# One core: a two-layer hybrid decoder step, with 64-row TensorE operands of the delta-rule recurrence laid side by side and the RG-LRU gate product moved behind the Gram products

## What was changed

In `squares`, levels 1 to 4, N and its transpose stand side by side for each unit, and one 64x128 operand is multiplied by itself: one matmul for each unit and half, where there were two of 64x64; two of the four blocks of the result are used. In the state chain, `kap` and `rti`, both parts of G24, and `bkT` and G3T become the halves of 64x128 loaded operands: `right_side` also starts the outputs, `next_state` also ends them, and `outputs` is gone. VectorE and ScalarE copy in more, smaller instructions. The gate product L566 moves behind the Gram products and the seventh of the eight parts of the q projection.

```diff
@@ -236,17 +236,18 @@
         Ex = cx
-        NW = W1[:, 0:2, :].rearrange("p w (u c) -> p w u c", c=CH)
-        kap, rti = KR[:, :, 0, :], KR[:, :, 1, :]
+        NW = W1[:, 0:2, :].rearrange("p a b -> p (a b)").rearrange("p (u w c) -> p u w c", w=2, c=CH)
+        half = [slice(0, HD), slice(HD, P)]
+        kap, rti = ([KR[r, :, w if i == 0 else 1 - w, :] for i, r in enumerate(half)] for w in range(2))
         bti, kti = BK[:, :, 0, :], BK[:, :, 1, :]
-        half = [slice(0, HD), slice(HD, P)]
         av, kkv, kmod, tmp = (W2[:, k, :] for k in range(4))
-        bkT = W2[:, 0:2, :].rearrange("p w (u c) -> p w u c", c=HD)
+        bG = W2[:, 0:2, :].rearrange("p a b -> p (a b)").rearrange("p (u w c) -> p u w c", w=2, c=CH)
+        btU, G3T = ([bG[r, :, w if i == 0 else 1 - w, :] for i, r in enumerate(half)] for w in range(2))
+        ktU = W2[:, 2, :].rearrange("p (u c) -> p u c", c=HD)
...
         G24 = G[:, 0, :].rearrange("p (u w c) -> p u w c", u=U, w=2)
-        G3T = G[:, 1, 0:256].rearrange("p (u c) -> p u c", c=CH)
         xr = G[:, 0:2, :].rearrange("p a b -> p (a b)")
@@ -560,11 +561,6 @@
                     fill(G0, H, C_Q, 512, range(0, 6))
-                    pe.wait_ge(s["conv_ready"], DONE(n))
-                    pe.wait_ge(s["a_ready"], DONE(n))
-                    for k in range(4):
-                        last = mm(M2[:, P * k:P * k + P], gatew[:, k, :], lu[:, k % 2, :], start=True, stop=True)
-                    last.then_inc(s["lru_mm"], 1)
@@ -580,19 +576,26 @@
                     for u in range(U):
-                        for r, m in zip(half, (M0, M1)):
-                            last = mm(m[r, 256 + CH * u:256 + CH * u + CH], kap[r, u, :], bti[r, u, :], start=True,
+                        for i, (r, m) in enumerate(zip(half, (M0, M1))):
+                            last = mm(m[r, 256 + CH * u:256 + CH * u + CH], kap[i][:, u, :], bti[r, u, :], start=True,
                                       stop=True)
                     last.then_inc(s["gA_mm"], 1)
-                    fill(G0, H, C_Q, 512, range(6, KC)).then_inc(s["q_mm"], 1)
+                    fill(G0, H, C_Q, 512, range(6, 7))
+                    pe.wait_ge(s["conv_ready"], DONE(n))
+                    for k in range(4):
+                        last = mm(M2[:, P * k:P * k + P], gatew[:, k, :], lu[:, k % 2, :], start=True, stop=True)
+                    last.then_inc(s["lru_mm"], 1)
+                    fill(G0, H, C_Q, 512, range(7, KC)).then_inc(s["q_mm"], 1)
...
                         pe.sem_inc(L["settled"], 1)
-                        for w in range(0 if level < 5 else 1, 2):
-                            for u in range(U):
-                                for r, m in zip(half, (M0, M1)):
-                                    last = mm(m[r, 256 * w + CH * u:256 * w + CH * u + CH],
-                                              NW[r, 1 - w, u, :], NW[r, w, u, :], start=True, stop=True)
+                        for u in range(U):
+                            for r, m in zip(half, (M0, M1)):
+                                if level < 5:
+                                    last = mm(m[:, P * u:P * u + P], NW[r, u, :, :], NW[r, u, :, :], start=True, stop=True)
+                                else:
+                                    last = mm(m[r, 256 + CH * u:256 + CH * u + CH], NW[r, u, 0, :], NW[r, u, 1, :],
+                                              start=True, stop=True)
                         last.then_inc(s["inv_mm"], 1)
@@ -604,7 +607,7 @@
                             for r, m in zip(half, HB):
-                                last = mm(m[r, 256 + CH * u:256 + CH * u + CH], NW[r, 1, u, :], Q[r, u, :],
+                                last = mm(m[r, 256 + CH * u:256 + CH * u + CH], NW[r, u, 1, :], Q[r, u, :],
                                           start=True, stop=True)
@@ -668,15 +671,20 @@
+                    def column(p, m):
+                        return 256 + HD * (NCH * p + m)
+
                     def right_side(m):
...
                         for p in range(PAIRS):
-                            u = NCH * p + m
+                            u, c = NCH * p + m, column(p, m)
                             for r, o in zip(half, HB):
-                                mm(o[r, HD * p:HD * p + HD], kap[r, u, :], prev[r, p, :], start=True, stop=False)
+                                mm(o[:, c:c + HD], KR[r, u, :, :], prev[r, p, :], start=p == 0, stop=False,
+                                   skip_group_check=True)
                             for r, o in zip(half, HB):
-                                last = mm(o[r, HD * p:HD * p + HD], G24[r, u, 0, :], Vst[r, u, :], start=False, stop=True)
+                                last = mm(o[:, c:c + HD], G24[r, u, :, :], Vst[r, u, :], start=False, stop=True,
+                                          skip_group_check=True)
                         last.then_inc(s["rh_mm"], 1)
@@ -693,25 +701,13 @@
                         for p in range(PAIRS):
-                            u = NCH * p + m
-                            c = slice(P + HD * p, P + HD * p + HD)
+                            u, c = NCH * p + m, column(p, m)
                             for r, o in zip(half, HB):
-                                mm(o[r, c], bkT[r, 0, u, :], Ub[r, p, :], start=True, stop=False)
+                                mm(o[:, c:c + HD], bG[r, u, :, :], Ub[r, p, :], start=False, stop=False,
+                                   skip_group_check=True)
                             for r, o in zip(half, HB):
-                                mm(o[r, c], bkT[r, 1, u, :], Vst[r, u, :], start=False, stop=True)
-
-                    def outputs(m):
-
-                        prev = S[:, m % 2]
-                        for p in range(PAIRS):
-                            u = NCH * p + m
-                            c = slice(256 + HD * u, 256 + HD * u + HD)
-                            for r, o in zip(half, HB):
-                                mm(o[r, c], rti[r, u, :], prev[r, p, :], start=True, stop=False)
-                            for r, o in zip(half, HB):
-                                mm(o[r, c], G3T[r, u, :], Ub[r, p, :], start=False, stop=False)
-                            for r, o in zip(half, HB):
-                                last = mm(o[r, c], G24[r, u, 1, :], Vst[r, u, :], start=False, stop=True)
+                                last = mm(o[r, c:c + HD], ktU[r, u, :], Vst[r, u, :], start=False, stop=True,
+                                          skip_group_check=True)
                         return last
@@ -728,8 +724,7 @@
                     gates(1)
-                    next_state(0)
-                    outputs(0).then_inc(s["s_mm"], 1)
+                    next_state(0).then_inc(s["s_mm"], 1)
                     gates(2)
@@ -738,8 +733,7 @@
                     probs(1, M0, M1).then_inc(s["pT1_mm"], 1)
-                    next_state(1)
-                    outputs(1).then_inc(s["y_mm"], 1)
+                    next_state(1).then_inc(s["y_mm"], 1)
                     pe.wait_ge(s["pT0_act"], DONE(n))
@@ -993,15 +987,19 @@
                             act.wait_ge(s["q_mm5"], STEP(n, level - 1, 5))
-                        w = 0 if level < 5 else 1
-                        A(NW[half[0], w:], M0[half[0], 256 * w:512].rearrange("p (w u c) -> p w u c", u=U, c=CH),
-                          ACT.Copy).then_inc(s["inv_act"], 1)
+                        if level < 5:
+                            sq = M0[:, :].rearrange("p (u w c) -> p u w c", w=2, c=CH)
+                            A(NW[half[0], :, 0, :], sq[half[1], :, 0, :], ACT.Copy)
+                            last = A(NW[half[0], :, 1, :], sq[half[0], :, 1, :], ACT.Copy)
+                        else:
+                            last = A(NW[half[0], :, 1, :], M0[half[0], 256:512].rearrange("p (u c) -> p u c", c=CH), ACT.Copy)
+                        last.then_inc(s["inv_act"], 1)
                     power(1)
...
                     btm = M3[:, :].rearrange("p (u r c) -> p u r c", r=2, c=HD)
-                    for w in range(2):
-                        for r in range(2):
-                            last = A(bkT[half[r], w, :, :], btm[half[w], :, r, :], ACT.Copy)
+                    for r in range(2):
+                        A(btU[r], btm[half[0], :, r, :], ACT.Copy)
+                        last = A(ktU[half[r]], btm[half[1], :, r, :], ACT.Copy)
                     last.then_inc(s["bt_out"], 1)
@@ -1305,10 +1303,13 @@
                     dve.wait_ge(s["exps_ready"], DONE(m))
-                    tt(kap, v4(kkv), v4(Ex), ALU.mult)
+                    for i, r in enumerate(half):
+                        tt(kap[i], v4(kkv[r]), v4(Ex[r]), ALU.mult)
                     tt(bti, v4(av), v4(Em), ALU.mult)
                     tt(kti, v4(kmod), v4(Em), ALU.mult)
-                    tt(rti, v4(xsr), v4(Ep[:, :]), ALU.mult).then_inc(s["bd_ready"], 1)
+                    for i, r in enumerate(half):
```

(48 more changed lines are left out.)

## The program it belongs to

```python
def wkv_step(s, inp):                    # group B, one token
    r, w, k, v, kk, a = inp
    sa = jnp.einsum("bhvk,bhk->bhv", s, -kk)
    s = s * w[:, :, None, :] + sa[..., None] * (kk * a)[:, :, None, :] + v[..., None] * k[:, :, None, :]
    return s, jnp.einsum("bhvk,bhk->bhv", s, r)
...
# group C: the gate products of rglru_mix
    gr = jax.nn.sigmoid((jnp.einsum("btnd,nde->btne", ub, lp["lru_gate_a_w"]).reshape(bsz, t, C_WIDTH)
                         + lp["lru_gate_a_b"]).astype(f32))
    gi = jax.nn.sigmoid((jnp.einsum("btnd,nde->btne", ub, lp["lru_gate_x_w"]).reshape(bsz, t, C_WIDTH)
                         + lp["lru_gate_x_b"]).astype(f32))
...
def hybrid_layer(x, c, pos0, k_buf, v_buf, shift_prev, wkv0, conv_buf, h0, lp):
    h = rmsnorm(x, lp["norm_pre"]) * (1.0 + scale_m[:, None]) + shift_m[:, None]
    proj = h @ lp["w_in"]
...
    y = jnp.concatenate([ya, yb, yc], axis=-1) @ lp["w_out"]
    x = x + gate_m[:, None] * rmsnorm(y, lp["norm_post"])
```

## Baseline

| | |
|---|---|
| measured, median of three | 2918.71 us |
| the profiled execution, its own time | 2916.38 us |
| its span in the trace | 2914.6 us |
| TensorE matmuls busy | 2777.3 us (95%), 27476 records |
| TensorE weight loads busy | 2168.5 us (74%) |
| VectorE busy | 1720.8 us (59%) |
| ScalarE busy | 1258.9 us (43%) |
| chain that ended last | TensorE 72%, issue 15%, VectorE 7% |

### One profiled run, no edit

One profiled execution on the slowest core, in us unless ns is written; L12 is line 12 of the kernel. 1 busy time (PEld: TensorE's weight loads), 2 busy tenths in 40 slices (PEclk: granted clock), 3 DMA queues, 4 the chain that ended last, 5 costly groups with the idle time before them and its releaser, 6 DMA issues.

```text
span 2914.6 us, 68057 instructions
## 1 busy us (share of the span) xinstructions
PE 2777.3 (95%) x27476; PEld 2168.5 (74%) x27476; DVE 1720.8 (59%) x4645; ACT 1258.9 (43%) x2898; POOL 254.6 (9%) x357
## 2 busy tenths in 40 slices
PE   6999999999999999998769999999999999999977
PEld 5777777788877777785458777777878877777753
DVE  2666666666666666665416666666656666666654
ACT  1454444444444444443215444444544554444432
POOL 0100011110110001100001100011101101011000
PEclk7999999999999999999769999999999999999997
DMA  9100000000000000000660000000000000000001
GB/s 373 67 24 17 24 17 24 24 16 24 24 24 21 19 17 23 24 16 17 211 238 17 24 18 22 16 24 24 22 18 24 24 24 16 24 16 23 16 18 33
DMA packets 51131, 119.98 MB, mean 41 GB/s; under 512 B 13296, under 2 KB 22640, under 8 KB 50544
## 3 DMA queue, kind: packets, MB, share of 16 engines
q1 hardware_dynamic: 50064, 114.37, 11.2%
q10 hardware_dynamic: 736, 0.87, 0.1%
HBM read 96.83 MB, written 18.41 MB: 40 GB/s over the span
## 4 chain that ended last, share of the span: by engine, by line
PE 72%; issue 15%; DVE 7%; DMA 2%; POOL 1%; SPq 1%; ACT 1%; POOLq 0%; DVEq 0%; ACTq 0%
PE G L457 26%; PE M L770 10%; PE G L452 7%; PE M L594 5%; PE M L448 4%; PE M L607 3%; PE G L463 2%; PE G L667 2%; PE M L452 2%; DMA RB<-in_w_mod 1%; PE G L448 1%; PE M L580 1%; PE M L646 1%; PE M L566 1%; PE M L677 1%
## 5 line engine op out<-in xcount | busy, mean ns | idle before, releaser
L457 PE MATMUL G<-hT,w_in 128*128 128x128 f32 x8192 | 1009.5, 280 | 3.3 <-issue 3.3
L457 PEld LDWEIGHTS G<-hT,w_in 128*128 128x128 f32 x8192 | 956.0, 193 | 55.7 <-issue 42.2
L770 PE MATMUL M<-w_out,yT 128*128 128x512 f32 x1024 | 453.0, 596 | 6.1 <-DVE yT L1513 6.1
L770 PEld LDWEIGHTS M<-w_out,yT 128*128 128x128 f32 x1024 | 193.4, 191 | 225.5 <-issue 223.9
L452 PE MATMUL G<-w_in,hT 128*128 128x512 f32 (+1 forms) x1024 | 290.7, 437 | 0.0
L452 PEld LDWEIGHTS G<-w_in,hT 128*128 128x128 f32 x1024 | 149.4, 191 | 94.0 <-issue 91.8
L1375 DVE TENSOR_TENSOR Q<-Q,M 64x256 f32<-64x256 f32 x320 | 133.8, 418 | 125.8 <-PE M L607 122.6
L594 PEld LDWEIGHTS M<-W 64*64 64x64 f32 x4608 | 147.5, 135 | 24.3 <-issue 24.3
L1162 POOL TENSOR_TENSOR RA<-RA,small 128x1024 f32<-128x1024 f32 x32 | 60.6, 1893 | 1200.7 <-DVE small L1427 1200.7
L594 PE MATMUL M<-W 64*64 64x64 f32 x4608 | 162.5, 219 | 0.0
L1035 ACT ACTIVATE RA<-RA,small 128x256 f32<-128x256 f32 x256 | 125.8, 492 | 0.0
(11 more groups left out here) (397 smaller groups left out, 4360.5 us busy)
## 6 DMA issues: line engine op xcount, KB each, us to landing
w_in<-in_w_in SPq DMA_DIRECT2D x8, 2048.0 KB, 16.5
RA<-in_w_mod SPq DMA_DIRECT2D x16, 512.0 KB, 7.1
W<-in_w_mod SPq DMA_DIRECT2D x16, 512.0 KB, 8.0
xa<-in_x_prompt SPq DMA_DIRECT2D x16, 512.0 KB, 3.4
w_out<-in_w_out SPq DMA_DIRECT2D x2, 4096.0 KB, 18.3
G<-in_x_prompt SPq DMA_DIRECT2D x16, 512.0 KB, 3.4
x_mid<-RA SPq DMA_DIRECT2D x16, 512.0 KB, 2.7
xa<-x_mid SPq DMA_DIRECT2D x16, 512.0 KB, 3.4
```

Of the source, the lines that this page charges most:

```text
L457: last = mm(out[0:width, :], Win[:, k, col:col + width], H[:, k, :], start=k == 0, stop=k == KC - 1)
L770: last = mm(o[:, :], yT[:, k, :], Wout[:, k, 512 * h:512 * h + 512], start=k == 0, stop=k == KC - 1)
```

## Expected

TensorE's own matmuls were taken to bound the tiles. Squares 8 us more, state chain 6 less and the moved gate product 10 less summed to about 8 us less: 2911 us, range 2890 to 2924.

## Measured

Slower: a run takes 0.98% more time than it did.

The changed kernel takes 2947.51 us (median of four runs, 2944.86 to 2952.17) against 2919.81 us of the kernel before beside it: ratio 1.0098, 95% interval 1.0085 to 1.011. It is 27.7 us slower, where 8 us faster was forecast.

What follows compares the result with a forecast made beforehand.

Steps and rivals of the forecast that it cites:

- What bounds the kernel: In the tiles: TensorE, its matmuls busy for 95% of the span, so its own matmul list and few waits count.
- A loaded operand of 128 columns isn't cheaper for having few moving columns: State chain: two loads of a matmul take 0.232 us, so right_side goes from 0.53 to 0.93 us, 0.40 more.
- Then next_state is two wide and two narrow pairs, 0.73 us, 0.59 less: State chain, one chunk: next_state with outputs falls from 1.32 us by 0.59, a wide pair costing 0.23 us.
- halving the gain of the chain to 6 us: State chain: of 12 us net gain only half counted, as part of the 1.32 us is a fixed start that stays.
- 0.06 us more a level: Squares: eight 64x128 matmuls take 1.09 us against 1.03 for sixteen 64x64; over 4 levels and 32 tiles 8 us more.
- The moved gate product, 10 us less: Gate product behind the Grams: loses its wait for the convolution, 10.2 us over the kernel.
- The feared other side: Split copies and masks end behind the 2 us projections; TensorE waits 0.5 us a tile, 16 us: 2927 us; slower 0.12.

## Afterwards

### Why the prediction was wrong

The change makes the kernel 27.7 us slower because TensorE, which bounds every tile, spends 1.22 us more on its own matmuls in each of 32 tiles, 39 us, of which the moved gate product gives back about 10. Below, a wide product is one with 64 rows and a loaded operand of 128 columns, a narrow one has 64 columns, and a pair is two such products on the two halves of the partitions. The main cause is the changes of width: each change between wide and narrow neighbours costs TensorE about 0.14 us in the state chain (right side, solution and next state of each chunk of 64 tokens), and 0.09 us between multiply and squares. The wide products themselves save nothing to set against it, since a wide pair takes twice as long as a narrow one (0.23 against 0.12 us). In one chunk of the state chain the three changes inside the new next state come to about 0.42 us (an estimate, 3 x 0.14), and the chunk's stages grew by 0.375 us.

- **What bounds the kernel: right.** TensorE's own list of matmuls sets the time. Its busy time grew by 44.5 us, with 13% fewer records.
- **"A loaded operand of 128 columns isn't cheaper for having few moving columns": right.** The right side, whose four narrow pairs became four wide ones, was to grow by 0.40 us per chunk and grew by 0.43 (0.61 to 1.04). With the moving columns of three of its four pairs doubled it took 1.09 us, so the load sets it. The Trainium skill, "TensorE: Matmul & The Clock Gate", section "LDWEIGHTS (loading the stationary operand)", says that a load's time goes by its columns, not by its rows. The trace agrees: sixteen loads of 128 rows and 128 columns go at 0.116 us each, and a wide pair with 64 rows, two loads on each half, follows at 0.23 us, against 0.12 for a narrow pair.
- **"Then next_state is two wide and two narrow pairs, 0.73 us, 0.59 less": this step failed.** The next state with the outputs was to shrink from 1.32 us by 0.59, and took 1.26, 0.055 less. The sum had a price for the width of each product and none for going from one width to the other; halving the gain of the chain to 6 us was for another reason, a fixed start. In the timeline of the changed kernel a wide pair ahead of a narrow one lasts 0.37 us instead of 0.23, and a narrow one ahead of a wide one 0.26 instead of 0.12. With the same products in the order wide, wide, narrow, narrow the stage took 0.97 us, and the kernel 2929.88 us. That is 17.6 us less than the changed kernel (15.7, if each is set against the kernel before as measured beside it), for two changes fewer in each of 64 chunks: 0.12 to 0.14 us a change, and 0.14 by the stage. The Trainium skill, "TensorEngine Tiling (Array Packing)", section "Key Properties", says that changing the tiling mode, not just the tile, drains TensorE. The trace and the reordered kernel agree that the change of shape is paid for, at about 0.14 us; that it is a drain, no run here shows. Instead of a net gain of 6 us, the state chain's stages give 0.75 us a tile, 24 us of loss (2 x 0.43 less 2 x 0.055); with the state chain changed alone the kernel took 2949.09 us, 31.2 more than the kernel before.
- **Squares, "0.06 us more a level": the right direction, mis-sized.** The multiply and the squares behind it together grew by 0.15 us at levels 2 to 4. The squares' own 0.06 was right, but the multiply, whose loaded operand stayed narrow, now stands in front of wide products and hands over 0.09 us later. With the squares changed alone the kernel took 2936.35 us, 18.5 more, where 8 us were forecast.
- **The moved gate product, 10 us less: right.** With it alone the kernel took 2905.31 us, 12.6 less, and the wait for the convolution is gone from the trace.
- **The feared other side, copies that end too late and cost 0.5 us a tile, 16 us: hardly.** No new wait stands in the tiles of the changed kernel. The wait for Q ahead of the first right side grew from 6.9 to 9.4 us in all tiles together; the rest of the loss comes from matmuls. With the chain changed alone the wait for the convolution was 15.3 instead of 10.2 us, for which the smaller VectorE instructions ahead of it are the likely, untested reason.

The three parts, each changed alone, add up to 37 us (18.5 + 31.2 - 12.6), 9 more than the whole change. The wait for the convolution explains 5 of them: it is longer with the chain alone and gone in the whole. The other 4 stay open.

In the state chain the forecast took fewer matmuls for a gain. But the columns that are loaded stayed the same (in the state chain of one chunk, 14 narrow pairs against 6 wide and 2 narrow ones, 14 x 64 columns either way), and what was new, the changes of width, had no row in the sum. It could have been read ahead: in the trace of the kernel before, eight narrow pairs of the squares hand over to the next product, of 128 rows and 128 columns, after 1.03 us, though pairs within a narrow stage follow at 0.117 (a line of four records each), 0.94 us for eight. Some 0.09 us there hung on the step to another shape. Nearer still is the last multiply of each tile, which stands ahead of wide products (the attention scores of another group):

```profile
685.84 0.68 PE L607 MATMUL M<-Q,W 64*64 64x64 f32 x16
686.45 1.14 PE L646 MATMUL M<-kT,stA 64*128 64x256 f32 x8
```

It hands over after 0.61 us, where the same multiply ahead of the narrow squares does so after 0.52 (671.59 to 672.11). These are the 0.09 us that the multiplies lost when the squares behind them became wide.

### What to carry to other kernels

Where short products are bound by the load of the stationary operand, count loaded columns, not matmuls: merging two 64-column operands into one of 128 saved nothing here, with 64 moving columns. Keep products of one operand shape together; in this kernel the order alone of eight small products was worth 16 to 18 us. Look at the hand-over from one stage to the next in the trace before, as well as at the stages. And time the parts of a double change apart: the gate product by itself is faster by 12.6 us, and the rest buries it.

### What the runs showed of the hardware that was not expected

A change between 64x64 and 64x128 loaded operands costs about 0.14 us in the state chain, in either direction (0.37 against 0.23, 0.26 against 0.12), more than a whole narrow pair (0.12). Ahead of the squares it is 0.09 us. At such a change in the state chain the load of the next operand starts with its matmul, where inside a stage of one width it starts 0.06 us ahead of it. Two products with 64 rows and 128 columns on the two halves overlap: the pair's four loads take 0.23 us, where full loads behind each other take 0.116 us each. And 64 added moving columns in three of four wide pairs cost 0.05 us together.
